# Memory rows through the weight ring in the GLA stage, and late small loads, in an eight-core hybrid decoder layer

## What was changed

- The four memory-row loads of 512 KB are gone from the x stage. The memory rows are now eight units `ms` of the ring, two before each of the first four wide units of the GLA stage. ScalarE squares each in its slot with a row sum; the slot is free for loading after that, and TensorE has no products for it.
- The statistics of the memory rows are separate from those of x: sum at `WIDE[5]`, root two units later, inverse, diagonal and spread at `WIDE[6]`. The sum, the root and the inverse of x no longer cover the memory rows.
- The second copy of block 0 of x comes at unit `("q0", 8)` instead of after unit 1, into another buffer, and is added last; block 1's squares go straight into the sum.
- The small GLA loads (gate weights, bias, masks, norm weight) come at `("q0", 12)` instead of at unit 3.
- `SPREAD_AT` still takes `FILL[6:6 + 24]`, and `FILL` now holds the `ms` units too.

```diff
 WIDE, NARROW = [u for name in ("gk2", "gk3", "dk0") for u in units_of(name)], units_of("q1") + units_of("q2")
-FILL = [u for n, wide in enumerate(WIDE) for u in (wide, *NARROW[len(NARROW) * n // len(WIDE):len(NARROW) * (n + 1) // len(WIDE)])]
+MEM_ROWS = units_of("ms")
+FILL = [u for n, wide in enumerate(WIDE) for u in (*MEM_ROWS[2 * n:2 * n + 2], wide, *NARROW[len(NARROW) * n // len(WIDE):len(NARROW) * (n + 1) // len(WIDE)])]
...
-LO_COUNT = [sum(BY_DVE[v] == BY_DVE[u] for v in range(u + 1)) for u in range(NU)]
+LO_COUNT = [sum(BY_DVE[v] == BY_DVE[u] and UNITS[v][0] != "ms" for v in range(u + 1)) for u in range(NU)]
...
-HALF_AT = {UNITS.index(("q0", 6 + n)): n for n in range(len(HALVES))}
-SQUARES_AT = {UNITS.index(("xa", 11)): (0, 1), UNITS.index(("q0", 12)): (2, 3)}
+ACC_AT = UNITS.index(("q0", 8))
+GLA_IN_AT = UNITS.index(("q0", 12))
...
-MEM_SPREAD_AT = UNITS.index(("gk2", 0))
+MEM_STAT_AT, MEM_NORM_AT = UNITS.index(WIDE[5]), UNITS.index(WIDE[6])
...
-        acc, xsq = mix[:, 0:SEQ], [at_b[:, 2 * n:2 * n + 2, :].rearrange("p b c -> p (b c)") for n in range(X_TMP)]
-        ms = [mix[:, SEQ:D], gk[:, :], e1[:, :], qnat[:, 0:D // 2]]
+        acc, xsq0, xsq = mix[:, 0:SEQ], mix[:, SEQ:D], [at_b[:, 2 * n:2 * n + 2, :].rearrange("p b c -> p (b c)") for n in range(X_TMP)]
...
+        def parts_before(u):
+
+            while UNITS[u][0] == "ms":
+                u -= 1
+            return u
+
+        def used_with(u):
+
+            before = 0
+            while UNITS[u - 1 - before][0] == "ms":
+                before += 1
+            return 1 + before + (UNITS[u][0] == "mw" and UNITS[u][1] % 2 == 1)
...
 SyncE:
-            def half(j):
-
-                n, c = HALVES[j]
-                sp.dma_start(ms[j], mem[n * P:(n + 1) * P, c * (D // 2):(c + 1) * (D // 2)]).then_inc(mem_in[j], 16)
...
-                if u == FIRST["q0"] + 3:
+                if u == GLA_IN_AT:
...
-                if u in HALF_AT:
-                    half(HALF_AT[u])
                 slot, _, before = RAW_SLOT[u]
-                if before is not None:
+                if before is not None and UNITS[before][0] == "ms":
+                    sp.wait_ge(hi_done, before + 1)
+                elif before is not None:
                     sp.wait_ge(unit_used, before + 1)
...
+                elif name == "ms":
+                    n, c = divmod(i, D // UNIT)
+                    src = mem[n * P:(n + 1) * P, c * UNIT:(c + 1) * UNIT]
...
-                if u == 1:
-                    sp.dma_start(acc, x_t[0, :, :]).then_inc(acc_in, 16)
+                if u == ACC_AT:
+                    sp.dma_start(xsq0, x_t[0, :, :]).then_inc(acc_in, 16)
 ScalarE:
                 if u >= PARTS:
-                    act.wait_ge(unit_used, u - PARTS + 1)
+                    act.wait_ge(unit_used, parts_before(u - PARTS) + 1)
                 dst, src = w_hi[:, u % PARTS, :], raw(u)
+                if name == "ms":
+                    act.activation(src, src, ACT.Square, accum_out=ssm[:, i // 4, i % 4:i % 4 + 1]).then_inc(hi_done, 1)
+                    return
...
-                if k == 1:
-                    act.wait_ge(acc_in, 16)
-                    act.activation(acc, acc, ACT.Square).then_inc(acc_set, 1)
                 if k > 0:
-                    if k > X_TMP:
-                        act.wait_ge(x_added, k - X_TMP)
-                    act.activation(xsq[k % X_TMP][:, 0:TOK_A], xta[:, k, :], ACT.Square)
-                    act.activation(xsq[k % X_TMP][:, TOK_A:SEQ], xtb[:, k, :], ACT.Square).then_inc(x_sq, 1)
-
-            def squares(j):
-
-                n, c = HALVES[j]
-                act.wait_ge(mem_in[j], 16)
-                act.activation(ms[j], ms[j], ACT.Square, accum_out=(ssx, ssx2)[c][:, n:n + 1]).then_inc(mem_sq, 1)
+                    if k > X_TMP + 1:
+                        act.wait_ge(x_added, k - X_TMP - 1)
+                    to = acc if k == 1 else xsq[k % X_TMP]
+                    act.activation(to[:, 0:TOK_A], xta[:, k, :], ACT.Square)
+                    act.activation(to[:, TOK_A:SEQ], xtb[:, k, :], ACT.Square).then_inc(x_sq, 1)
+
+            def first_squares():
+
+                act.wait_ge(acc_in, 16)
+                act.activation(xsq0, xsq0, ACT.Square).then_inc(acc_set, 1)
...
-                for j in SQUARES_AT.get(u, ()):
-                    squares(j)
+                if u == ACC_AT + 4:
+                    first_squares()
                 if u == NORM_UNIT:
-                    roots()
+                    roots(x_stat, x_root, slice(2, ROWS))
...
-                if u == MEM_SPREAD_AT:
+                if u == MEM_STAT_AT + 2:
+                    roots(mem_stat, mem_root, slice(0, 2))
+                if u == MEM_NORM_AT:
                     copy_mem_factors()
 VectorE:
-                if k > 0:
-                    if k == 1:
-                        dve.wait_ge(acc_set, 1)
-                    else:
-                        dve.wait_ge(x_added, k - 1)
+                if k > 1:
+                    if k > 2:
+                        dve.wait_ge(x_added, k - 2)
                     dve.tensor_tensor(acc, acc, xsq[k % X_TMP], ALU.add).then_inc(x_added, 1)
...
+            def first_added():
+
+                dve.wait_ge(acc_set, 1)
+                dve.wait_ge(x_added, KT - 2)
+                dve.tensor_tensor(acc, acc, xsq0, ALU.add).then_inc(acc_last, 1)
+
+            def mem_statistics():
+
+                dve.wait_ge(hi_done, END["ms"])
+                dve.tensor_reduce(var[:, 0:2], ssm, AXX, ALU.add).then_inc(mem_stat, 1)
+                dve.wait_ge(mem_stat, 1)
+                dve.tensor_scalar(var[:, 0:2], var[:, 0:2], 1.0 / D, EPS, ALU.mult, ALU.add).then_inc(mem_stat, 1)
+
+            def mem_norms():
+
+                dve.wait_ge(mem_root, 2)
+                c = slice(0, 2)
+                inverse_root(var[:, c], root_[:, c], tmp[:, c], inv[:, c], mem_inv, 0)
+                diagonals(invm[:, :], 2, 0)
...
+                if u == ACC_AT + 8:
+                    first_added()
                 if u == NORM_UNIT:
                     statistics()
                     norms()
+                if u == MEM_STAT_AT:
+                    mem_statistics()
+                if u == MEM_NORM_AT:
+                    mem_norms()
 TensorE:
             def row_sums():
 
-                pe.wait_ge(x_added, KT - 1)
+                pe.wait_ge(acc_last, 1)
...
             def spread_mem():
 
                 pe.wait_ge(mem_diag, 1)
-                pe.wait_ge(spread_act, 2)
+                pe.wait_ge(g_amasked, 2)
...
                 if k == G_SCORES:
                     if h == 0:
+                        pe.wait_ge(spread_act, 2)
+                    if h == 2:
                         pe.wait_ge(invm_set, 1)
...
-                if u == MEM_SPREAD_AT:
+                if u == MEM_NORM_AT:
                     spread_mem()
```

More of the change, by code:

```diff
@@ L83 @@
 XA_COLS, LR_AT = 3 * P, 2 * P
-WIDTH = {"xa": 512, **{f"q{c}": 512 for c in range(3)}, "gk2": 128, "gk3": 128, "mw": 512, "mt": 512,
+WIDTH = {"xa": 512, "ms": 512, **{f"q{c}": 512 for c in range(3)}, "gk2": 128, "gk3": 128, "mw": 512, "mt": 512,
          **{f"m{d}": 256 for d in range(MS)}, **{f"w{d}": 512 for d in range(MS)}, **{f"dv{s}": 256 for s in range(3)},
@@ L93, in units_of @@
 def units_of(name):
-    n = 4 if is_x_rows(name) or name[0] == "w" else KT // 2 if name == "mt" else KT * WIDTH[name] // UNIT
+    n = 4 if is_x_rows(name) or name[0] == "w" else KT // 2 if name == "mt" else MS if name == "ms" else KT * WIDTH[name] // UNIT
     return [(name, i) for i in range(n)]
@@ L148 @@
 END = {name: max(u for u, (n, _) in enumerate(UNITS) if n == name) + 1 for name in WIDTH}
-SEC_NO = {name: n for n, name in enumerate(sorted((n for n in WIDTH if n[0] != "w" and n not in ("xa", "mt", "gk2", "gk3")), key=lambda name: END[name]))}
+SEC_NO = {name: n for n, name in enumerate(sorted((n for n in WIDTH if n[0] != "w" and n not in ("xa", "mt", "ms", "gk2", "gk3")), key=lambda name: END[name]))}
 NU = len(UNITS)
-PACKED = [u for u, (name, _) in enumerate(UNITS) if not is_x_rows(name)]
+PACKED = [u for u, (name, _) in enumerate(UNITS) if not is_x_rows(name) and name != "ms"]
 PACKED_NO = {u: n for n, u in enumerate(PACKED)}
@@ L191 @@
 ROWS = 2 + NBLK
-HALVES = [(n, c) for n in range(2) for c in range(2)]
 COLUMNS_AT = {k: (k,) if k < 5 else (5, 6) if k == 5 else (k + 1,) if k < 10 else (11, 12) if k == 10 else (k + 2,) if k < 14 else () for k in range(KT)}
 X_TMP = 2
-HALF_AT = {UNITS.index(("q0", 6 + n)): n for n in range(len(HALVES))}
-SQUARES_AT = {UNITS.index(("xa", 11)): (0, 1), UNITS.index(("q0", 12)): (2, 3)}
+ACC_AT = UNITS.index(("q0", 8))
+GLA_IN_AT = UNITS.index(("q0", 12))
 SUMS_AT = UNITS.index(("xa", 12))
@@ L248, in gla_stages @@
     for name, i in FILL:
-        n = UNIT // WIDTH[name]
+        n = 0 if name == "ms" else UNIT // WIDTH[name]
         for k in range(n * i, n * i + n):
@@ L422, in build @@
```

(51 more changed lines are left out.)

## The computation

```python
def rmsnorm(x, w):
    xf = x.astype(jnp.float32)
    y = xf * lax.rsqrt(jnp.mean(xf * xf, axis=-1, keepdims=True) + EPS)
    return (y * w.astype(jnp.float32)).astype(x.dtype)

def memory_attention(q, mem_n, w_mem_kv):       # mem_n = rmsnorm(mem, mem_norm_w), mem: (1, 256, 2048)
    kv = mem_n @ w_mem_kv
    mk, mv = jnp.split(kv, 2, axis=-1)
    ...
    logits = jnp.einsum('bshc,bmhc->bhsm', q.astype(jnp.float32), mk.astype(jnp.float32))
    p = jax.nn.softmax(logits, axis=-1)
    return jnp.einsum('bhsm,bmhc->bshc', p, mv.astype(jnp.float32)).astype(q.dtype)

h = rmsnorm(x, norm_pre_w[l])                   # x: (1, 1024, 2048)
proj = h @ w_in[l]
dq, dk, dv, gq, gk, gv, g_lr, mq, gate = jnp.split(proj, IN_SPLIT_IDX, axis=-1)
a = dilated_attention(...)                      # 12 heads
log_alpha = jax.nn.log_sigmoid(g_lr @ w_gla_gate2[l] + b_gla_gate[l]) / GLA_TAU
o_gla = gla_attention(...)                      # 4 heads
o_mem = memory_attention(...)                   # 4 heads
mix = jnp.concatenate([a, o_gla, o_mem], axis=-1)
y = (mix * jax.nn.silu(gate)) @ w_out[l]
x = x + rmsnorm(y, norm_post_w[l])
```

## Where the time went without the edit

| stretch (us) | PE busy | granted clock | DMA share | GB/s | ACT busy | DVE busy |
|---|---|---|---|---|---|---|
| 0 to 10 | 1.79 | 1.00 | 0.69 | 191 | 3.66 | 3.73 |
| 10 to 20 | 8.65 | 1.00 | 1.05 | 309 | 7.59 | 4.65 |
| 20 to 30 | 9.32 | 1.00 | 0.98 | 297 | 7.75 | 8.34 |
| 30 to 40 | 10.00 | 1.00 | 0.99 | 307 | 9.18 | 10.00 |
| 40 to 50 | 10.00 | 1.00 | 0.99 | 276 | 7.09 | 8.59 |
| 50 to 60 | 10.00 | 1.00 | 0.95 | 305 | 6.94 | 5.23 |
| 60 to 70 | 6.35 | 0.66 | 0.46 | 153 | 10.00 | 10.00 |
| 70 to 80 | 10.00 | 1.00 | 0.30 | 93 | 6.57 | 5.36 |
| 110 to 120 | 8.24 | 1.00 | 0.77 | 167 | 4.55 | 9.82 |
| 120 to 130 | 8.06 | 0.83 | 0.29 | 99 | 2.99 | 5.12 |

### One profiled run, no edit

One profiled execution on the slowest core, in us unless ns is written; L12 is line 12 of the kernel. 1 busy time (PEld: TensorE's weight loads), 2 busy tenths in 40 slices (PEclk: granted clock), 3 DMA queues, 4 the chain that ended last, 5 costly groups with the idle time before them and its releaser, 6 DMA issues.

```text
span 694.6 us, 10553 instructions; the slowest of 8 cores (684.9 to 694.6 us)
## 1 busy us (share of the span) xinstructions
PE 647.7 (93%) x3874; PEld 573.3 (83%) x3874; DVE 298.8 (43%) x481; ACT 354.9 (51%) x671; POOL 400.7 (58%) x333
## 2 busy tenths in 40 slices
PE   4997998998978999999999999999989999999894
PEld 3786986786867888888899989999979999989673
DVE  4888538357594222222242131421222442442687
ACT  4878445446573344444454363655462433433574
POOL 1342237446584555566656666666776766765573
PEclk9998999999998999999999999999999999999998
DMA  8997238487243455555544454545736533546581
GB/s 242 291 294 231 84 105 193 125 191 183 95 121 92 132 173 165 170 168 172 175 157 150 160 176 143 186 141 139 232 108 170 162 93 103 163 125 206 180 257 63
DMA packets 65350, 113.18 MB, mean 163 GB/s; under 512 B 11687, under 2 KB 17895, under 8 KB 65300
## 3 DMA queue, kind: packets, MB, share of 16 engines
q1 hardware_dynamic: 62608, 106.51, 51.6%
q0 software_dynamic: 2000, 4.79, 2.5%
q10 hardware_dynamic: 692, 1.22, 0.5%
HBM read 111.39 MB, written 6.99 MB: 170 GB/s over the span
## 4 chain that ended last, share of the span: by engine, by line
PE 75%; DVE 9%; ACT 5%; DMA 5%; issue 4%; SPq 1%; POOL 0%; DVEq 0%; ACTq 0%
PE ps L1468 21%; PE ps L1421 5%; PE ps L1422 5%; PE ps L1423 5%; PE ps L1403 4%; PE ps L1379 4%; PE ps L1378 4%; PE ps L1377 4%; PE ps L1407 4%; PE ps L1404 4%; DMA xtb<-in_x_t 3%; DMA w_raw<-in_w_units 2%; ACT w_hi L697 2%; PE ps L1528 1%; PE ps L1596 1%
## 5 line engine op out<-in xcount | busy, mean ns | idle before, releaser
L623 POOL TENSOR_TENSOR w_lo<-w_raw,w_hi 128x512 fp32r<-128x512 f32 x237 | 323.7, 1389 | 212.2 <-ACT w_hi L697 210.3
L697 ACT ACTIVATE w_hi<-w_raw 128x512 fp32r<-128x512 f32 (+1 forms) x314 | 187.4, 622 | 152.9 <-PE ps L1423 47.8
L1468 PE MATMUL ps<-hTa_hi,w_hi 128*128 128x352 f32 (+1 forms) x352 | 95.2, 352 | 3.4 <-POOL w_lo L623 1.9
L995 DVE TENSOR_TENSOR w_lo<-w_raw,w_hi 128x512 fp32r<-128x512 f32 x61 | 57.1, 939 | 85.9 <-ACT w_hi L697 85.7
L1468 PE MATMUL ps<-hTa_lo,w_hi 128*128 128x352 f32 (+1 forms) x352 | 89.2, 335 | 0.0
L1421 PE MATMUL ps<-w_hi,hTa_hi 128*128 128x256 f32 x288 | 81.5, 283 | 0.6 <-POOL w_lo L623 0.5
L1468 PE MATMUL ps<-hTa_hi,w_lo 128*128 128x352 f32 (+1 forms) x320 | 80.9, 335 | 0.0
L1422 PE MATMUL ps<-w_lo,hTa_hi 128*128 128x256 f32 x288 | 80.2, 279 | 0.0
L1423 PE MATMUL ps<-w_hi,hTa_lo 128*128 128x256 f32 x288 | 80.2, 278 | 0.0
L1468 PEld LDWEIGHTS ps<-hTa_hi,w_hi 128*128 128x128 f32 x352 | 59.4, 195 | 9.8 <-POOL w_lo L623 2.7
L1403 PE MATMUL ps<-w_hi,hTa_hi 128*128 128x512 f32 x112 | 47.2, 422 | 15.9 <-ACT hTa_hi L706 8.2
(11 more groups left out here) (250 smaller groups left out, 1238.8 us busy)
## 6 DMA issues: line engine op xcount, KB each, us to landing
w_raw<-in_w_units SPq DMA_DIRECT2D x274, 256.0 KB, 3.3
w_raw<-in_x_units SPq DMA_DIRECT2D x32, 256.0 KB, 2.7
xta<-in_x_t SPq DMA_DIRECT2D x16, 384.0 KB, 7.5
bias_tables<-bias_rows SPq DMA_DIRECT2D x12, 320.0 KB, 7.1
over_v<-in_w_units SPq DMA_DIRECT2D x14, 256.0 KB, 4.0
w_raw<-in_w_units SPq DMA_DIRECT2D x16, 192.0 KB, 9.2
tab<-bias_tables POOLq DMA_DIRECT2D x12, 256.0 KB, 3.7
xtb<-in_x_t SPq DMA_DIRECT2D x16, 128.0 KB, 10.3
```

The source lines that it names most:

```text
L623: pool.tensor_tensor(low(u), raw(u), r32(w_hi[:, u % PARTS, :]), ALU.subtract).then_inc(lo_pool, 1)
L697: act.activation(dst[:, 0:n], src[:, 0:n], ACT.Copy).then_inc(hi_done, 1)
L1468: mm = pe.matmul(out_, wt, (thi, tlo)[part], start=first and n == 0 and opens, stop=final and n == len(passes) - 1 and closes)
```

## Forecast, written ahead of the run

It took TensorE to run almost without pause in the x stage, stopping only for arriving data. From 692.8 us it took 8.1 and added 3.2, giving 687.9, stated as 687.5 us, range 681.5 to 693.5.

## Measured

Slower: a run takes 1.7% more time than it did.

The changed kernel took 705.90 us (median of four, 705.63 to 706.17), the kernel before 695.28 us beside it (median of four, 690.93 to 762.07). The ratio is 1.0168 with a 95% interval of 1.0135 to 1.0201, so the change makes the kernel 1.7% slower. The prediction was 687.5 us.

A forecast was written before the change was run, and what follows sets the result against it.

The forecast's parts named there:

- delay a block of x: x stage: TensorE waited 3.6 us ahead of the eleventh block; moving 2.1 MB of memory rows out should remove it.
- the clock's dip: x stage: after TensorE's stop one block took 7.09 us where the next took 4.43; 2.7 us to gain.
- two early waits: x stage: TensorE waits of 1.8 us, to go with the seven small loads and the late first-block copy.
- the GLA term: GLA stage: eight squares moved to ScalarE, taking ring and lookahead places, were to cost 3.2 us in all.
- the wide unit's split: GLA stage: it would start only some 1.4 us before TensorE needs it, in three places; about 2 us lost.
- The sum's other term: GLA stage: two squares ahead of head 0's gate split, on a chain TensorE already awaits 2.5 us; about 1.2 us more.
- the way to the other side: GLA stage: memory loads meet bias-table spreads in the shortened ring, TensorE's clock falls, 8 us or more returned; 697 us.

## Review

### Why the prediction was wrong

The prediction took 8.1 us off the x stage and gave 3.2 us back in the GLA stage, for 687.5 us. The x stage gave 7.9 us on the core that it had been sized from and 5.0 us on the median core; the GLA stage gave back 18.6 us, and the kernel took 705.9 us.

**The main cause.** The memory rows, now eight units of the weight ring, and what hangs on them (the places of the spreads and the late memory norm) made the GLA stage 139.3 us long where it had been 120.7 us (medians over the eight cores). Without those units, the late small loads and the late copy of x's first block kept in place, and with the memory norm made one wide unit earlier, the stage took 120.0 us and the kernel 689.0 us, beside 698.3 us for the kernel before on the same chip (ratio 0.983, interval 0.967 to 1.000). So the 18.6 us belong to the memory rows' new way, in three shares and a small rest. Each share is a difference of two runs, each read from one profiled execution, and they are taken off in one order; another order could size them otherwise.

- **Places in the lookahead, 5.8 us.** With the units cut to 16 of 512 columns, loads and squares alike, and the spreads at their old weight units, the stage still took 130.6 us against 124.8 us without the units. The times of these two kernels, 702.5 and 693.4 us on two chips, lie further apart, so this share may be larger. ScalarE works four units ahead, and a memory unit counts as one while TensorE spends no time on it. The rounding of the second wide unit so fell behind head 0's gate functions on ScalarE; TensorE waited 4.26 us, and after that its granted clock stood at 0.66 from 100 to 110 us: the first 18 matmuls took 5.49 us, the next 18 took 2.79 us. A wait that the kernel before had on every core, 2.5 to 3.7 us for a head's last scaled keys, is gone in all runs with the units, so part of the new wait only takes its place. The Trainium skill, "PSUM — Partial Sum Buffer", section "Engine vs sequencer instructions", states that the queues of ScalarE, VectorE and GpSimd are strictly first in, first out; by that rule, a rounding that is written behind 3.4 us of gate functions can't pass them, and the trace agrees, with the gate functions from 95.71 us and the rounding at 99.05 us.
- **The spreads came forward, 6.5 us.** The list that places the 24 spreads of the bias tables counts units, so with eight memory units in it each spread stood three to eight weight units earlier. In time they were not issued earlier against the x stage: the first came 5.0 us ahead of its end in both kernels (84.1 us and 92.8 us). What changed is the company: weight units alone before, memory rows among them now. With each spread back beside its old weight unit (first issue at 95.7 us) the stage took 132.8 us instead of 139.3 us, and the kernel 701.7 us. On the slowest cores the spreads had landed after 9.1 us in the median (7.1 us in the kernel before, 7.8 us with the spreads back), memory rows after 8.5 us, and ScalarE had waited 9.8 us for memory rows and 20.7 us for weight units. Once the chain leads from a weight unit that took 13.39 us to land through its rounding and a gate function to a query transpose, for which TensorE stood 5.8 us. That wait isn't due to the shift alone: with the spreads back it was still 3.9 us on the slowest core, and it is gone only with all spreads out of the stage.
- **The memory norm came late, 4.8 us.** Without the memory units the stage took 124.8 us with the norm where the change put it and 120.0 us with it one wide unit earlier. VectorE reached the inverse and the diagonal only after head 2's scan; TensorE waited 4.4 us for them on every core, here and in the changed kernel, then ran at half clock: 0.43 us for a matmul of 512 columns where 0.23 us is usual.
- The bytes and the squares together make up the rest, 2.2 us (132.8 less 130.6), within the scatter of the cores, and no cost of either is shown. The four add up to 19.3 us, less 0.7 us by which the stage without them was shorter than before.

**The x stage, as predicted in kind.** The step was that 2.1 MB of memory rows and the seven small loads delay a block of x and cost 3.6 us, that the clock's dip adds 2.7 us, and that two early waits cost 1.8 us; 8.1 us at most. On the core whose trace had been read all three waits are gone, and the block takes 4.44 us instead of 7.09 us. There the stage ended at 97.8 us before, and at 89.9 us after: 7.9 us. But that was the worst of the eight, with 5.4 us of waits where the others had 2.2 to 4.3 us; the median core went from 94.2 to 89.2 us, 5.0 us. The term was sized from one core. How much of it the memory rows gave and how much the small loads and the late copy is open, since no run moved them separately.

**The step that failed was the GLA term: 3.2 us forecast, 18.6 us measured.** Three parts of it:

- It took the wide unit's split to start 1.4 us before it is needed, 0.6 us short in each of three places, about 2 us. That compared TensorE's time with the split's time and did not ask what stands in ScalarE's own program between the two. With the units as mere places, TensorE's waits for a split came to 6.8 us, 4.3 us of it in one, against 2.3 us without them. The long one also cost clock (2.7 us, 5.49 less 2.79), for which the sum had no term. The sum's other term, 1.2 us more on head 0's chain, didn't show as the wait that it was tied to, the one for the last scaled keys, which is gone.
- It kept the memory norm out of the sum. The diff moved a link of TensorE's program (the spread matmul) behind a VectorE instruction that stands at the end of a long chain, and that had to be read from the order of VectorE's program.
- The meeting of memory loads and spreads was named only as the way to the other side: the clock falls, 697 us, which lay outside the stated range of 681.5 to 693.5 us. It is one of the mechanisms that acted. It was kept out of the sum, the shift of the spreads' places was not counted, and 697 us was too low for it and its company.

### What to carry to other kernels

A unit that passes through a ring takes a place in every engine's lookahead, whatever it costs the engine that sets the pace: count the lookahead in time of that engine and not in units, and look in the in-order program of the engine ahead of it for what the next real unit now stands behind. Tables of positions that count list entries (here the spreads) move when the list grows. When a rare step is moved, ask of each engine that takes part where its last input is made, since one 4.4 us wait also cost the clock behind it.

### What the runs showed of the hardware

A spread (320 or 160 KB each, from one row of DRAM to a table in DRAM) beside ring loads cost time in both places tried: moved to the value stage, 24 of them lengthened it from 130.0 to 149.6 us, while the GLA stage that they left took 125.4 us instead of 139.3 us. There the DMA share was 0.71 to 0.76 in the two stretches from 200 to 300 us and the granted clock 0.88 and 0.85, on the slowest core; the first of them begins 14 us before the value stage, and from 250 to 300 us the changed kernel had 0.54 and 1.00:

```profile
200.00:250.00 50.00, 41.74 (x198) 35.53 (x197) 14.54 (x31) 15.96 (x33) 21.43 (x17) 0.88 0.71 165
250.00:300.00 50.00, 43.55 (x210) 37.04 (x209) 7.85 (x13) 19.25 (x34) 22.95 (x18) 0.85 0.76 188
```

In the changed kernel a square of 128x512 with a row sum left two records on ScalarE, the square of 0.61 us and a read of the accumulator of 0.19 us, that overlap by about 0.1 us; the next square began 0.61 us after the first.
